# A decoder trunk with expert retrieval: where the retrieval's dots and adds stand between the dense work

## The chip, the cores and the metric

One core of a Trainium2 chip runs the kernel. The metric is the time of one execution on the device in microseconds, the median of several runs. TensorE (PE in the profile) does the matrix products and transposes, VectorE (DVE) the elementwise work and reductions, ScalarE (ACT) activations and copies out of PSUM, GpSimd (POOL) issues the row gathers, and SyncE (SP) issues the weight loads. Each engine takes its own instructions in order; engines are tied by semaphores.

## The reference

The input is 256 tokens of 1024 floats. Two layers run over them; each is

```
h   = rmsnorm(x);  proj = h @ w_in       # A q/k/v | B q/k/v | C c_q, c_kv, k_rope | 3 gates
y_a = dilated window attention           # 6 heads of 64
y_b = differential attention             # 4 heads, two softmax maps each
y_c = latent attention                   # 6 heads; rmsnorm(c_q) @ w_uq, rmsnorm(c_kv) @ w_ukv, rotary part
mix = sum_i sigmoid(gate_i) * (y_i @ w_branch_i)
x   = x + mix @ w_out
h2  = rmsnorm(x)
# retrieval: per token 8 heads x 16 picks out of 128*128 experts, by product keys
q   = h2 @ w_q;  top 16 of each half, top 16 of their 256 sums -> idx, gate = softmax(best)
x   = x + sum_e gate_e * gelu(u[idx_e] . h2) * v[idx_e]
```

After the layers x is normed once more and written out. All is float32. Each pick needs one row of u and one of v, 1024 floats each, that no other pick shares.

## The kernel before

The 256 tokens are two tiles of 128, one token to a partition. Four stages run one after the other: stage 0 and 1 are the tiles of layer 0, stage 2 and 3 those of layer 1. A stage has a first dense part (`dense_first`: norm, the input projections in chunks of 384 to 512 columns, transposes of queries and keys, the low-rank part, ten groups of attention) and a second one (`dense_second`: the three branches, w_out, the norm h2, the query product, and `route`, the search for the picks, which is VectorE's alone and takes it some 60 us).

The retrieval of a stage is spread over the stage after it, as work to fill VectorE's waits. `Retrieval(s, 0)` are 128 dots: `dot_step` (line 676) multiplies a gathered u row with h2, which ScalarE has copied into the PSUM tile `acc`, and sums it into `acts`. ScalarE then takes the gelu of `acts` (`gelu`, line 595), VectorE multiplies by the gates (`coefficients`, line 755). `Retrieval(s, 1)` are 128 adds of v rows: 96 are VectorE's (`add_step`, line 686: acc = row * coefficient + acc, each waits for the one before it), and those of two heads, `PE_HEADS`, are TensorE's (`add_rows`, line 1325: a product with a diagonal matrix of coefficients that ScalarE makes in `diagonals`), while VectorE is in `route`. `sums` (line 741) adds TensorE's part to x. The retrieval of stage 3 runs behind the last stage with nothing to fill but itself.

GpSimd gathers one row of each of the 128 tokens at a time into `rows`, a ring of 8 slots (line 463): 128 x 4 KB. It first copies the 16 indices of a head into `indexh` (line 452), then issues 16 gathers, each of which waits until VectorE or TensorE has used the row that stood in its slot. Most heads are written out, some run in a hardware loop of two heads (`gather_pairs`).

Where the dots and adds stand is written by hand: `fill.part(FILL[i])` places that many steps at a point of VectorE's program. Before, FILL = (10, 14, 12, 6, 6, 2): 10 dots ahead of the low-rank norms, 14 behind them, 12 behind the rotation, 6 behind each of the 12 steps of the attention loop (lines 845 to 858), 6 ahead of the branches, 2 behind each of their six halves, 2 ahead of h2 (line 962); then the coefficients, 32 adds, `route`, and 64 adds.

In ScalarE's `dense_first` one line a use stands in the order of TensorE's products: evac copies a bank of PSUM out. `root(s, 1, 2)` (line 532), the square root that the low-rank norms wait for (line 808), stands behind the copies of all a and b projections and behind `picks_exp`. The low-rank row itself is the first projection of the stage.

The weights come in 20 chunks a stage, 1.5 to 2.1 MB each, into three slots; SyncE issues a load as soon as the product that used the slot has ended (line 375). Gathers and weight loads share the transfer engines.

Of the kernel before, what the change touches and what calls it, by code (L numbers as in the profile page):

```python
# [19 lines left out]
U32 = mybir.dt.uint32  # L20
# [4 lines left out]
P = 128  # L25
# [16 lines left out]
HEADS, KEYS, TOPK = 8, 128, 16  # L42
# [61 lines left out]
FILL = (10, 14, 12, 6, 6, 2)  # L104
GATE_HALVES = (1, 2, 3, 4, 5, 6, 7, 8)
PE_HEADS = (2, 3)
# [19 lines left out]
def trunk(nc, x, rel_bias, w_in, g_mix, w_uq, g_cq, w_ukv, g_ckv, lam_vecs, g_subln, w_a, w_b, w_c, w_out, g_ffn,  # L126
          w_pq, keysT, peer_u, peer_v, g_final, ident_in, onehot_in, maskrow_in, count_in, rope_in, iota_in, out):
    table_dram = nc.dram_tensor("distance_bias", [BIAS_HEADS + 1, P, DISTS], F32, kind="Internal").ap()
    with ExitStack() as ctx:
# [60 lines left out]
        indexh = sb("indexh", [P, 2, TOPK], U32)  # L190
# [101 lines left out]
        index_copied = sem("index_copied")  # L292
# [5 lines left out]
        pool_steps = sem("pool_steps")  # L298
# [130 lines left out]
        def _(pool):  # L429
            def consumed(s, phase, head, n):  # L430


                if isinstance(head, int):
                    if head < 0:
                        s, phase, head = (s, 0, head + HEADS) if phase else (s - 1, 1, head + HEADS)
                    if phase and head in PE_HEADS:
                        pool.wait_ge(pe_rows_used, pe_rows(s, head) + n)
                        return
                    pool.wait_ge(rows_used, dve_rows(s, phase, head) + n)
                    return  # L440
                pool.wait_ge(rows_used, head * TOPK + (dve_rows(s, phase, 0) + n))

                pool.sem_inc(pool_steps, 1)

            def gather_head(s, phase, head, odd):

                known = isinstance(head, int)
                number = head + (s * 2 + phase) * HEADS

                if not known or number >= 2:  # L450
                    consumed(s, phase, head - 2, TOPK)
                nc.gpsimd.tensor_copy(indexh[:, odd, :], index[:, s % 2, bass.ds(head * TOPK, TOPK)])\  # L452
                    .then_inc(index_copied, 1)
                pool.wait_ge(index_copied, number + 1)
                if not known:
                    pool.sem_inc(pool_steps, 1)
                for k in range(TOPK):

                    if k >= RING:
                        consumed(s, phase, head, k + 1 - RING)  # L460
                    elif not known or number > 0:
                        consumed(s, phase, head - 1, k + 1 + TOPK - RING)
                    pool.indirect_dma_start(rows[:, k % RING, :], None, (peer_u, peer_v)[phase],  # L463
                                            bass.IndirectOffsetOnAxis(ap=indexh[:, odd, k:k + 1], axis=0))\
                        .then_inc(row_in[k % RING], 16)

            def gather_pairs(s, phase, first, end):
                with pool.Fori(first, end) as pair:
                    for odd in range(2):
                        gather_head(s, phase, pair * 2 + odd, odd)  # L470
# [3 lines left out]
            for s in range(STAGES):  # L474


                pool.wait_ge(index_ready.sem, index_ready.at(s, 0))
                for h in range(2):
                    gather_head(s, 0, h, h)
                gather_pairs(s, 0, 1, HEADS // 4)  # L480
                pool.wait_ge(index_ready.sem, index_ready.at(s, 1))
                gather_pairs(s, 0, HEADS // 4, HEADS // 2)

                for h in range(PE_HEADS[-1] + 3):
                    gather_head(s, 1, h, h % 2)
                gather_pairs(s, 1, (PE_HEADS[-1] + 3) // 2, HEADS // 2)
# [3 lines left out]
        def _(act):  # L490
# [18 lines left out]
            def dense_first(s):  # L509
# [14 lines left out]
                evac(s, AKT, kTA[:, :, now])  # L524
                evac(s, BQR, rowtmp[:, 0, :])
# [82 lines left out]
            def dense_second(s):  # L608
# [11 lines left out]
                if s > 0:  # L620
                    gelu(s - 1)
# [775 lines left out]
```

## Time and profile before

| | us |
|---|---|
| median of 3 runs | 2048.63 |
| lowest and highest | 2047.52, 2049.6 |
| the profiled execution | 2053.08 |
| its span, first to last instruction | 2051.2 |
| VectorE busy | 1491.2 |
| TensorE busy | 988.3 |
| GpSimd busy | 988.3 |
| ScalarE busy | 249.3 |

The profile is one execution. A stage can be told by VectorE's last add and the two additions of line 741: stage 1's retrieval work begins at 275 us, stage 2 begins at 718, stage 3 at 1200, the last retrieval at 1688. A row that ends in [x <-E line] says that the engine stood idle for x us ahead of the instruction, and what ended it. Idle time of an engine that nothing waits for costs nothing.

### The profile page before, as it was taken

To read this page: it belongs to the slowest core of one execution; us is meant where nothing else is said; L and a number is where in the kernel's file an instruction comes from. 1 tells how busy PE (TensorE), PEld (TensorE's weight loads), DVE (VectorE), ACT (ScalarE), POOL (GpSimd) and SP (SyncE) were. 2 spreads that over 40 slices of the span, in tenths; PEclk is the share of its full clock that TensorE was granted. 3 is DMA by queue.
4 is the path that set the end of the run, shared out by engine and by line. 5 is a ranking of instruction groups with operands and counts; after the bars stand their busy time and mean duration, and the time that the engine had idled before them with its cause. 6 is when DMAs were issued, how large, how long until landed. Compare 5 with 4: busy or idle time off the path is not lost.

```text
span 2051.2 us, 11941 instructions
## 1 busy us (share of the span) xinstructions
PE 988.3 (48%) x2670; PEld 487.7 (24%) x2670; DVE 1491.2 (73%) x2788; ACT 249.3 (12%) x539; POOL 988.3 (48%) x1092
## 2 busy tenths in 40 slices
PE   7688944636491085646655048463759000000910
PEld 4243522322240042223322024232324000000400
DVE  0032798885799936888589863888589989999188
ACT  1140111120110012111110011112011000000200
POOL 0000145453556624556356642555365566777574
PEclk9899977758696588767878569785879555555965
DMA  9875699999999999999998999999989899999997
GB/s 318 246 275 177 215 361 402 369 338 389 366 322 319 377 347 361 406 385 389 332 362 301 366 340 320 404 371 347 373 322 321 309 373 355 410 398 409 333 378 278
DMA packets 230609, 705.97 MB, mean 344 GB/s; under 512 B 18290, under 2 KB 38770, under 8 KB 230548
## 3 DMA queue, kind: packets, MB, share of 16 engines
q0 software_dynamic: 147456, 536.94, 69.5%
q1 hardware_dynamic: 83091, 168.35, 22.8%
q8 instruction: 22, 0.36, 0.1%
q14 instruction: 40, 0.32, 0.0%
HBM read 702.00 MB, written 3.21 MB: 344 GB/s over the span
## 4 chain that ended last, share of the span: by engine, by line
DVE 55%; PE 19%; DMA 16%; issue 5%; ACT 2%; POOL 1%; DVEq 1%; SPq 0%; POOLq 0%
DVE acc L686 21%; DVE rows L676 18%; PE proj L1128 12%; DMA rows<-peer_u,indexh 6%; DMA weights<-w_in 4%; DMA weights<-w_out 4%; DMA rows<-peer_v,indexh 3%; PE psT L1325 1%; PE proj L1150 1%; PE psO L1325 1%; PE psO L1272 1%; PE psT L1256 1%; DVE topi L999 1%; PE proj L1120 1%; DVE topi L992 1%
## 5 line engine op out<-in xcount | busy, mean ns | idle before, releaser
L463 POOL DMA_INDIRECT rows<-peer_u,indexh x512 | 482.9, 943 | 427.1 <-DVE rows L676 316.5
L463 POOL DMA_INDIRECT rows<-peer_v,indexh x512 | 491.0, 959 | 373.1 <-DVE acc L686 164.6
L676 DVE SCALAR_TENSOR_TENSOR rows<-rows,acc 128x1024 f32<-128x1024 f32 x512 | 602.2, 1217 | 37.2 <-DMA rows<-peer_u,indexh 31.2
L686 DVE SCALAR_TENSOR_TENSOR acc<-rows,coef,acc 128x1024 f32<-128x1024 f32 x376 | 484.4, 1288 | 105.6 <-DMA rows<-peer_v,indexh 59.8
L1128 PE MATMUL proj<-weights,hT 128*128 128x512 f32 (+2 forms) x752 | 347.1, 622 | 45.8 <-DMA weights<-w_in 21.7
L1325 PE MATMUL psT<-rows,attention 128*128 128x512 f32 x256 | 136.9, 618 | 393.6 <-DMA rows<-peer_v,indexh 393.6
L1128 PEld LDWEIGHTS proj<-weights,hT 128*128 128x128 f32 x752 | 155.5, 211 | 224.2 <-issue 165.0
L1325 PEld LDWEIGHTS psT<-rows,attention 128*128 128x128 f32 x256 | 50.2, 198 | 456.4 <-issue 370.7
L1150 PE MATMUL proj<-weights,hT 128*128 128x512 f32 x240 | 138.6, 730 | 0.0
L1325 PE MATMUL psO<-rows,attention 128*128 128x512 f32 x256 | 134.4, 607 | 0.0
L452 POOL COPY indexh<-index 128x16 uint32<-128x16 uint32 (+1 forms) x64 | 14.2, 222 | 245.1 <-DVE index L1050 244.8
L1120 PE MATMUL proj<-ident,hrow 128*128 128x128 f32 x64 | 12.2, 338 | 222.3 <-DVE hrow L771 211.7
L1256 PE MATMUL psT<-ident,attention 128*128 128x128 f32 x96 | 24.8, 368 | 136.9 <-DVE recip L910 62.7
L808 DVE RECIPROCAL stat<-stat 128x2 f32<-128x2 f32 x4 | 0.7, 166 | 114.5 <-ACT stat L506 114.5
L492 ACT ACTIVATE attention<-ident,coef 128x128 f32<-128x128 f32 x128 | 48.3, 398 | 257.8 <-PE psO L1325 253.2
L1150 PEld LDWEIGHTS proj<-weights,hT 128*128 128x128 f32 x240 | 55.4, 242 | 69.2 <-issue 68.0
L569 ACT ACTIVATE attention<-attention,negmax 128x128 f32<-128x128 f32 (+1 forms) x80 | 34.5, 447 | 298.8 <-DVE negmax L884 298.8
L1120 PE MATMUL proj<-ident,mixers 128*128 128x128 f32 x140 | 27.0, 330 | 83.3 <-DVE mixers L863 41.9
L1325 PEld LDWEIGHTS psO<-rows,attention 128*128 128x128 f32 x256 | 50.3, 196 | 64.7 <-issue 64.7
L1128 PE MATMUL proj<-weights,mixers 128*128 128x512 f32 x132 | 63.7, 645 | 1.9 <-ACT mixers L492 1.9
L951 DVE TENSOR_TENSOR xs<-proj,xs 128x512 f32<-128x512 f32 x8 | 5.5, 692 | 79.8 <-PE proj L1128 79.8
L1120 PEld LDWEIGHTS proj<-ident,hrow 128*128 128x128 f32 x64 | 9.0, 172 | 228.1 <-DVE hrow L771 202.8
(178 smaller groups left out, 1001.5 us busy)
## 6 DMA issues: line engine op xcount, KB each, us to landing
weights<-w_in SPq DMA_DIRECT2D x33, 2048.0 KB, 14.4
weights<-w_out SPq DMA_DIRECT2D x8, 2048.0 KB, 18.8
weights<-w_pq SPq DMA_DIRECT2D x8, 2048.0 KB, 14.4
weights<-w_in SPq DMA_DIRECT2D x10, 1536.0 KB, 14.9
rows<-peer_u,indexh POOLq DMA_INDIRECT x512, 7.1
rows<-peer_v,indexh POOLq DMA_INDIRECT x512, 5.9
rows<-w_in SPq DMA_DIRECT2D x3, 2048.0 KB, 16.7
weights<-w_c SPq DMA_DIRECT2D x4, 1536.0 KB, 12.1
```

The source lines that it names most:

```text
L463: pool.indirect_dma_start(rows[:, k % RING, :], None, (peer_u, peer_v)[phase], bass.IndirectOffsetOnAxis(ap=indexh[:, odd, k:k + 1], axis=0))\
L492: return nc.scalar.activation(dst, src, ACT.Copy, scale=scale)
L569: last = nc.scalar.activation(probs[:, b, m, 0:nk], logits[:, b, m, 0:nk], ACT.Exp, bias=negmax[:, b, m:m + 1], **acc)
L676: V.scalar_tensor_tensor(out=rows[:, slot, :], in0=rows[:, slot, :], scalar=1.0, in1=acc[:, :], op0=ALU.mult, op1=ALU.mult, accum_out=acts ...
L686: V.scalar_tensor_tensor(out=after, in0=rows[:, slot, :], scalar=coef[:, bass.ds(k, 1)], in1=before, op0=ALU.mult, op1=ALU.add).then_inc(r ...
L992: V.max_index(topi[:, j, 0:8], tops[:, j, 0:8], raw)
L999: noted(V.max_index(topi[:, j, 8:16], tops[:, j, 8:16], scores[:, j, :]))
L1120: last = nc.tensor.transpose(bank[0:rows_out, j * P:(j + 1) * P], src, ident[:, :])
L1128: last = nc.tensor.matmul(bank[:, 0:width], lhs[c], rhs[c], start=(c == 0), stop=(c == kc - 1))
L1150: last = nc.tensor.matmul(proj[bank_of(s, GATES[g])][:, :], hT[:, c, :], w[:, c, :], start=(c == 0), stop=(c == KC - 1))
L1256: last = nc.tensor.transpose(psT[:, at:at + P], probs[:, b, m, c * P:(c + 1) * P], ident[:, :])
L1325: last = nc.tensor.matmul(vsum[half][:, :], diags[:, j % DIAGS, :], rows[:, slot, half * BANK:(half + 1) * BANK], start=(j == 0), stop=(j ...
```

## The change

Four edits. (1) `root(s, 1, 2)` moves up in ScalarE's order, behind the copy of the a-keys. (2) The dots stand elsewhere: FILL = (12, 34, 10, 2), the 34 now behind the rotary key, and 2 at each of three places in an attention step, behind `masked`, `weigh` and `outputs`. So all 128 are done when attention ends; the gelu and the coefficients follow there. (3) What `dense_second` places between its steps are now adds, ADDS = (6, 3, 10, 4, 10), so that 48 stand ahead of routing; TensorE's heads are 3 and 4 in place of 2 and 3. (4) The 256 gathers of a stage are written out one by one, without loops, and read `index` itself; the copies into `indexh` go.

```diff
--- before.py
+++ after.py
@@ -101,9 +101,10 @@
 GROUPS = 10
-FILL = (10, 14, 12, 6, 6, 2)
+FILL = (12, 34, 10, 2)
+ADDS = (6, 3, 10, 4, 10)
 GATE_HALVES = (1, 2, 3, 4, 5, 6, 7, 8)
-PE_HEADS = (2, 3)
+PE_HEADS = (3, 4)
 PE_PICKS = len(PE_HEADS) * TOPK
 DIAGS = 8
 RING = 8
@@ -427,47 +425,25 @@
         @block.gpsimd
         def _(pool):
...
+            def consumed(s, phase, k):
+                head, n = divmod(k, TOPK)
+                if phase and head in PE_HEADS:
+                    pool.wait_ge(pe_rows_used, pe_rows(s, head) + n + 1)
+                else:
+                    pool.wait_ge(rows_used, dve_rows(s, phase, head) + n + 1)
+            def gather(s, phase, k):
+                if k >= RING:
+                    consumed(s, phase, k - RING)
+                elif phase:
+                    consumed(s, 0, PICKS + k - RING)
+                elif s > 0:
+                    consumed(s - 1, 1, PICKS + k - RING)
+                pool.indirect_dma_start(rows[:, k % RING, :], None, (peer_u, peer_v)[phase],
+                                        bass.IndirectOffsetOnAxis(ap=index[:, s % 2, k:k + 1], axis=0))\
+                    .then_inc(row_in[k % RING], 16)
             pool.wait_ge(proj_ready.sem, proj_ready.at(1, W_CHUNKS[W_EXTRA - 1][1]))
@@ -475,15 +451,13 @@
                 pool.wait_ge(index_ready.sem, index_ready.at(s, 0))
-                for h in range(2):
-                    gather_head(s, 0, h, h)
-                gather_pairs(s, 0, 1, HEADS // 4)
+                for k in range(PICKS // 2):
+                    gather(s, 0, k)
                 pool.wait_ge(index_ready.sem, index_ready.at(s, 1))
-                gather_pairs(s, 0, HEADS // 4, HEADS // 2)
-                for h in range(PE_HEADS[-1] + 3):
-                    gather_head(s, 1, h, h % 2)
-                gather_pairs(s, 1, (PE_HEADS[-1] + 3) // 2, HEADS // 2)
+                for k in range(PICKS // 2, PICKS):
+                    gather(s, 0, k)
+                for k in range(PICKS):
+                    gather(s, 1, k)
         @block.scalar
@@ -522,6 +496,7 @@
                 evac(s, AQT, qTA[:, :, :], scale=HD ** -0.5)
                 evac(s, AV, vA[:, t, :])
                 evac(s, AKT, kTA[:, :, now])
+                root(s, 1, 2)
                 evac(s, BQR, rowtmp[:, 0, :])
                 evac(s, BKR, rowtmp[:, 1, :])
                 evac(s, BQT, qTB[:, :, :], scale=HD ** -0.5)
@@ -529,7 +504,6 @@
                 evac(s, BKT, kTB[:, :, now])
                 if s > 0:
                     picks_exp(s - 1)
-                root(s, 1, 2)
                 evac(s, CT, cT[:, :, :])
                 evac(s, G0, gates[:, 0:BANK])
                 for i in range(2):
@@ -557,6 +531,8 @@
                     if 0 <= i - 1 < GROUPS:
                         transposed(s, i - 1, nk)
                 root(s, 2, 4)
+                if s > 0:
+                    gelu(s - 1)
             def exps(s, g, nk):
                 b = g % 2
@@ -617,8 +593,6 @@
                 root(s, 3, 1)
                 for i in range(2):
                     evac(s, H2T0 + i, hT[:, 4 * i:4 * i + 4, :])
-                if s > 0:
-                    gelu(s - 1)
                 for i in range(2):
                     evac(s, PQR0 + i, rowtmp[:, i, :])
                 for i in range(2):
@@ -811,10 +785,6 @@
                 V.scalar_tensor_tensor(out=cnorm[:, Q_RANK:], in0=crow[:, Q_RANK:Q_RANK + KV_RANK],
                                        scalar=stat[:, 9:10], in1=gckv[:, :], op0=ALU.mult, op1=ALU.mult)\
                     .then_inc(cnorm_ready.sem, 1)
-                fill.part(FILL[1])
-                if s > 0:
-                    picks_softmax(s - 1)
                 if s == 0:
                     dve.wait_ge(consts_in, 48)
@@ -836,6 +806,9 @@
                 V.tensor_copy(krow[:, :, HD:C_QK], krot[:, :].unsqueeze(1).to_broadcast([P, C_HEADS, ROPE]))\
                     .then_inc(krope_ready.sem, 1)
+                fill.part(FILL[1])
+                if s > 0:
+                    picks_softmax(s - 1)
                 for i in range(2):
                     dve.wait_ge(proj_free[bank_of(s, CQ0 + i)], freed(s, CQ0 + i))
                 q1, q2 = qrow[:, :, HD:HD + 16], qrow[:, :, HD + 16:C_QK]
@@ -845,8 +818,10 @@
                 for i in range(GROUPS + 2):
                     if i < GROUPS:
                         masked(s, i, t, nk)
+                    fill.part(FILL[3])
                     if 0 <= i - 1 < GROUPS:
                         weigh(s, i - 1, l, nk)
+                    fill.part(FILL[3])
                     if 0 <= i - 2 < GROUPS:
                         outputs(s, i - 2)
                     if i - 2 == 6:
@@ -863,6 +838,9 @@
                     last = V.scalar_tensor_tensor(out=yh, in0=yh, scalar=stat[:, 8 + h:9 + h], in1=gsub[:, :],
                                                   op0=ALU.mult, op1=ALU.mult)
                 last.then_inc(y_ready.sem, 1)
+                if s > 0:
+                    fill.rest()
+                    coefficients(s - 1)
             def masked(s, g, t, nk):
@@ -922,10 +900,10 @@
                         .then_inc(o_used.sem, 1)
-            def dense_second(s, dots, adds):
+            def dense_second(s, adds):
                 l, t = divmod(s, TILES)
                 dve.wait_ge(sig_ready.sem, sig_ready.at(s))
-                dots.part(FILL[4])
+                adds.part(ADDS[0])
                 for br in range(3):
                     for half in range(2):
                         cols = slice(half * BANK, (half + 1) * BANK)
@@ -942,8 +920,9 @@
                                 add.then_inc(mix_ready.sem, 1)
                             else:
                                 noted(add)
-                        dots.part(FILL[5])
+                        adds.part(ADDS[1])
                     settle()
+                adds.part(ADDS[2])
                 for half in range(2):
                     b = bank_of(s, WO0 + half)
                     xh = xs[:, t, half * BANK:(half + 1) * BANK]
@@ -954,9 +933,7 @@
                 if t == 0:
                     dve.wait_ge(ffn_params, 32 * (l + 1))
-                dots.rest()
-                if s > 0:
-                    dve.wait_ge(rows_used, dve_rows(s - 1, 1, 0))
+                adds.part(ADDS[3])
                 dve.wait_ge(root_ready.sem, root_ready.at(s, 3))
                 link(V.reciprocal(stat[:, 8:9], stat[:, 4:5]))
                 V.scalar_tensor_tensor(out=h2row[:, :], in0=xs[:, t, :], scalar=stat[:, 8:9], in1=gffn[:, :],
@@ -964,10 +941,7 @@
                 if s == 0:
                     first_norm(1)
-                if s > 0:
-                    coefficients(s - 1)
-                adds.part(PE_HEADS[0] * TOPK)
+                adds.part(ADDS[4])
                 for buf in range(2):
                     route(s, buf)
                 if s > 0:
@@ -1073,11 +1047,11 @@
             V.memset(headrow[:, :], 0.0).then_inc(headrow_zero, 1)
             V.memset(eps[:, :], EPS).then_inc(eps_set, 1)
             dense_first(0, Nothing())
-            dense_second(0, Nothing(), Nothing())
+            dense_second(0, Nothing())
             for s in range(1, STAGES):
                 dots, adds = Retrieval(s - 1, 0), Retrieval(s - 1, 1)
                 dense_first(s, dots)
-                dense_second(s, dots, adds)
+                dense_second(s, adds)
             picks_softmax(STAGES - 1)
             final_norm(0)
```

## Rows read from the trace of the kernel before

**Rows 1.** the page, bytes moved over the whole span

```profile
HBM read 702.00 MB, written 3.21 MB: 344 GB/s over the span
```

**Rows 2.** stretch: length, busy PE, PEld, DVE, ACT, POOL, PEclk, DMA, GB/s; last retrieval

```profile
1728.00:1740.00 12.00, 0.00 (x0) 0.00 (x0) 11.54 (x19) 0.00 (x0) 8.95 (x11) 0.50 1.03 410
```

**Rows 3.** the page's groups of instructions, VectorE's dots and adds

```profile
L676 DVE SCALAR_TENSOR_TENSOR rows<-rows,acc 128x1024 f32<-128x1024 f32 x512 | 602.2, 1217 | 37.2 <-DMA rows<-peer_u,indexh 31.2
L686 DVE SCALAR_TENSOR_TENSOR acc<-rows,coef,acc 128x1024 f32<-128x1024 f32 x376 | 484.4, 1288 | 105.6 <-DMA rows<-peer_v,indexh 59.8
```

**Rows 4.** the same view by stretch, the five phases of stage 2

```profile
718.00:820.00 102.00, 71.96 (x197) 36.81 (x197) 49.77 (x101) 19.12 (x34) 34.17 (x38) 0.83 0.95 354
820.00:940.00 120.00, 57.52 (x149) 29.46 (x150) 101.21 (x220) 18.74 (x52) 68.17 (x77) 0.68 1.01 391
940.00:1049.00 109.00, 63.68 (x172) 30.06 (x173) 75.09 (x91) 11.79 (x23) 52.23 (x56) 0.77 0.98 370
1049.00:1107.00 58.00, 56.49 (x128) 24.55 (x126) 55.86 (x217) 9.63 (x24) 34.04 (x35) 0.97 0.90 316
1107.00:1200.00 93.00, 0.00 (x0) 0.00 (x0) 83.66 (x67) 0.00 (x0) 60.39 (x68) 0.52 0.95 349
```

**Rows 5.** the same view, phases A to C of stage 3, then 1

```profile
1201.00:1304.00 103.00, 71.76 (x197) 36.69 (x197) 48.08 (x98) 19.12 (x34) 33.13 (x38) 0.85 0.93 338
1304.00:1431.00 127.00, 67.16 (x196) 38.28 (x196) 107.30 (x218) 22.92 (x52) 67.88 (x77) 0.70 0.97 368
1431.00:1537.00 106.00, 66.31 (x175) 31.45 (x176) 75.79 (x93) 12.04 (x24) 52.62 (x57) 0.77 0.93 350
...
275.00:320.00 45.00, 21.84 (x63) 10.73 (x63) 40.71 (x86) 6.92 (x15) 29.67 (x33) 0.73 0.95 359
320.00:454.00 134.00, 67.39 (x196) 38.16 (x196) 111.48 (x226) 22.81 (x52) 70.48 (x79) 0.70 0.98 371
454.00:567.00 113.00, 63.62 (x172) 30.12 (x173) 75.83 (x93) 11.79 (x23) 52.94 (x57) 0.76 0.99 372
```

**Rows 6.** VectorE's waits in stage 2 and, last, stage 3: total us, times, longest

```profile
DVE stat L808 <- ACT stat L506: 43.5, 1, 43.5
DVE xs L951 <- PE proj L1128: 20.6, 2, 10.5
...
DVE mixers L919 <- PE psO L1272: 6.4, 5, 1.5
...
DVE coef L755 <- ACT coef L595: 4.3, 1, 4.3
...
DVE stat L808 <- ACT stat L506: 46.3, 1, 46.3
```

**Rows 7.** busy time by stretch, inside phase A of stage 2

```profile
718.00:730.00 12.00, 5.94 (x14) 3.76 (x15) 10.39 (x18) 3.80 (x5) 4.74 (x6) 0.50 0.62 231
...
742.00:754.00 12.00, 9.86 (x34) 5.74 (x33) 0.00 (x0) 1.74 (x4) 0.00 (x0) 1.00 1.05 384
```

**Rows 8.** ScalarE in order of time, phase A of stage 2: start, us, instruction

```profile
753.07 0.48 ACT L492 ACTIVATE kTA<-proj 128x384 f32<-128x384 f32 x1
...
779.23 0.30 ACT L506 ACTIVATE stat<-stat,eps 128x2 f32<-128x2 f32 x1
```

**Rows 9.** VectorE in order of time, a dot while weights load

```profile
804.88 1.22 DVE L676 SCALAR_TENSOR_TENSOR rows<-rows,acc 128x1024 f32<-128x1024 f32 x1 [0.81 <-DMA rows<-peer_u,indexh]
```

**Rows 10.** ScalarE in order of time, the root of stage 1

```profile
286.84 0.29 ACT L506 ACTIVATE stat<-stat,eps 128x2 f32<-128x2 f32 x1 [18.86 <-DVE mixers L670]
```

**Rows 11.** ScalarE in order of time, the sigmoid of stage 2

```profile
926.90 2.76 ACT L612 ACTIVATE gates<-gates 128x3072 f32<-128x3072 f32 x1
```

**Rows 12.** VectorE, then ScalarE in order of time, stage 2: h2, first diagonals

```profile
994.22 1.28 DVE L962 SCALAR_TENSOR_TENSOR h2row<-xs,stat,gffn 128x1024 f32<-128x1024 f32 x1
...
1017.31 2.45 ACT L492 ACTIVATE attention<-ident,coef 128x128 f32<-128x128 f32 x8 [1.40 <-PE proj L1313]
```

**Rows 13.** GpSimd in order of time, last retrieval, a gather behind the copy

```profile
1789.03 0.97 POOL L463 DMA_INDIRECT rows<-peer_u,indexh  x1 [0.96 <-DVE rows L676]
```

More of the change, by code:

```diff
@@ L189, in trunk @@
         index = sb("index", [P, 2, PICKS], U32)
-        indexh = sb("indexh", [P, 2, TOPK], U32)
         acts = sb("acts", [P, PICKS])
@@ L290, in trunk @@
         index_ready = mark("index_ready", 2)
-        index_copied = sem("index_copied")
         rows_used = sem("rows_used")
@@ L297, in trunk @@
         pe_sum_used = sem("pe_sum_used")
-        pool_steps = sem("pool_steps")
         gelu_ready = mark("gelu_ready", 1)
@@ L429, in _ @@
         def _(pool):
[L430 to L470, printed above, removed]
+            def consumed(s, phase, k):
[4 more added lines that the diff above has]
+                    pool.wait_ge(rows_used, dve_rows(s, phase, head) + n + 1)
```

## The prediction

> **What bounds the kernel now.** I read the page from the top: the bytes moved, then the transfer rate by stretch, then VectorE's own waits. The 1,024 row gathers are 128 x 1024 x 4 bytes = 0.524 MB each, 537 MB of the 702 MB read; the mean is 344 GB/s [rows 1]. What the transfer engines can do is read in the last retrieval, where nothing but gathers of u rows runs: 410 GB/s, one row per 0.524/410 = 1.28 us [rows 2]. VectorE's dot takes 1.22 us and an add 1.29 us plus the 0.15 us to the next, since each add waits for the one before it [rows 3]. So a stretch of dots alone is held by the transfers, and a stretch of adds by VectorE: 64 adds fill the 93 us from 1107 to 1200, 1.44 us each, at 349 GB/s [rows 4].
>
> The bytes of a stage don't change. So I write a stage's time as its bytes at 410 GB/s plus what is lost: length x (1 - rate/410), for five phases. In stage 2 [rows 4]: A, up to the first mask of attention, 102 us at 354: 13.9 us lost. B, attention, 120 us at 391: 5.6. C, branches, w_out, query and the adds ahead of routing, 109 us at 370: 10.6. D, routing, 58 us at 316: 13.3. E, the adds behind it, 93 us at 349: 13.8. Sum 57 of 482 us. In stage 3 [rows 5] A loses 18.1, B 13.0, C 15.5 us; in stage 1 A 5.6, B 12.7, C 10.5. These are the only microseconds that a new order can win in the stages.
>
> What VectorE waits for in stage 2: 43.5 us for the root behind the low-rank norms, 20.6 for the product with w_out, 6.4 + 3.4 (the second is a smaller group like it) for attention's outputs, 4.3 for the gelu [rows 6]. In stage 3 the root wait is 46.3 us [rows 6]. Tempting as 43.5 + 46.3 us look, they aren't the gain: in most of that idle time the weights load at the full rate (742 to 754: 384 GB/s with VectorE at 0) [rows 7].
>
> **The change part by part.**
>
> Root behind the a-keys. ScalarE finishes the a-keys' copy at 753.07 + 0.48 and runs the root at 779.23, behind four more copies and the picks' exponential [rows 8]. Moved, VectorE goes on at about 754.5: of the 43.5 us 25 go and 16 remain (two more dots, 2.3 us, stand ahead of it). TensorE also loses the 5 us it now waits for the normed low-rank row. The gathers that now run against the weights take longer (a dot waits 0.81 us for its row when both run, so 2.05 us a row instead of 1.14 to 1.28 [rows 9]), and so does TensorE's chain, but the transfers are kept full. Phase A then does 56 dots instead of 36. 20 x 1.28 = 25.6 us more, less what is recovered. Of A's 13.9 us, 5 are at the stage's start (718 to 730 at 231 GB/s: the norm of the new tile, unchanged [rows 7]); of the other 9 I take 7. In stage 3 likewise 10 of 18.
>
> Stage 1 is different, and here the move costs. VectorE is in routing until 273 and arrives late: the root runs at 286.84, having waited 18.86 us, and by then ScalarE has emptied everything up to the b-keys [rows 10]. Moved up, this wait stands ahead of the b copies: queued behind it are the b-query and b-key rows, their transposes, the b-values and the picks' exponential, and behind those TensorE's b-value product. About 10 us of TensorE work (a product of 7 us and the transposes around it) move behind 289, and one weight chunk less is preloaded (2.1 MB, 5.1 us at 410 GB/s) in a stretch where the transfers had room. TensorE's delay is hidden by 34 dots in one piece (at least 34 x 1.28 = 44 us). The chunk isn't: phase A of stage 1 loses 4 us. In stage 0 no rows are gathered and the next thing TensorE waits for is weights: 0.
>
> Two dots behind each step of an attention group. Still 6 per step (72 in all), 10 + 72 instead of 12 + 72 in B, so no work is added. Now weigh(g) and outputs(g-1) stand side by side and TensorE's transposes and value products of the step lie bare between them: 9.8 us in stage 2 and about 18 in stages 1 and 3 (the same two groups). Two dots, 2.3 us, cover each wait but the longest (2.8 us). The first eight steps also load gate and branch weights and are at the transfer limit already, where a wait only changes its name; the last ones are VectorE's. I take 3 of 5.6 us in stage 2 and 5 of 13 in stages 1 and 3. The masks' scores now have 2 dots in place of 6 between outputs and mask as cover; TensorE needs about 3 us for what lies before them, so up to 1 us per step can come back; that is why I take no more.
>
> Dots end with attention, the gelu follows, adds fill phase C: 6, then 3 behind each of 6 halves, 10, 4 and 10, 48 in place of 20 dots and 32 adds. The gelu's wait of 4.3 us goes (its table load falls before the last dot). In its place stands the sigmoid, until now done long before: table load and 2.76 us [rows 11], so 4 us behind the gelu, of which some 3 stand bare before the first add. With y the end of the head norms (940 in stage 2): sigmoid until y + 3.3, 6 adds until y + 11.9, six halves of one or two 0.7 us operations with 3 adds behind each (2 x 5.0 + 4 x 5.75, less the last 4.3) make the mixed rows ready at about y + 41 us instead of y + 26 (966); TensorE is held by it, but its wait for w_out goes, since w_out has loaded by then. Ten adds cover TensorE's first product with w_out and half of the second: 20.6 us become some 8. h2 is ready at y + 70 instead of y + 56 (994.22 + 1.28 against 940). From h2 to the end of the routing products TensorE needs 22 us (ScalarE's diagonals start at 1017.31) [rows 12]; now 32 adds more than cover it, then 10 adds, 14.4 us, leave 8 us of VectorE idle: a new stall. Routing starts at y + 92 without contention; the transfers need 48 x 1.28 + 6 chunks = 88 to 94 us for the same stretch, so both limits meet, and I take y + 97 against y + 109. That is 12 us, of which 5 are four rows fewer: 7 recovered at best. For the collisions of weights and rows I take 3 in stage 2, 4 in stage 3, 2 in stage 1.
>
> Heads 3 and 4 to TensorE. As many rows; they run under routing as before (phase D unchanged, 0). Phase E has 48 adds instead of 64: 16 x 1.44 = 23 us shorter, and its loss falls by a quarter: 3.5 us; 3 in stage 1.
>
> Gathers written out. POOL's copy of the indices and its waits cost it about 0.9 us at every 16th gather: the gather at 1789.03 follows an idle 0.96 us and a copy, where 0.30 is usual [rows 13]. In the pure dots POOL needs 16 x 1.24 + 0.87 = 20.7 us per head and the transfers 20.5, so the gain there is 0 to 3 us in 128 dots; elsewhere eight rows in flight hide it. 0. The price of fetching more code: the trace doesn't show it; 14 of 16 heads are already written out per stage, so between 0 and the same 0.9 us per head, and I take 0.
>
> The last retrieval keeps its order (adds, TensorE's 32 rows, adds; 48 + 48 instead of 32 + 64): 0.
>
> Sum: stage 1: -4 + 5 + 2 + 3 = 6; stage 2: 7 + 3 + 3 + 3.5 = 16.5; stage 3: 10 + 5 + 4 + 3.5 = 22.5. Together 45 us. The profiled execution took 2053.1 us (span 2051.2 and 1.9 around it), so 2008; it stands 4.5 us over the median, 2048.6, so the median should be 2048.6 - 45 = 2004.
>
> The traced rate bears on a rule. Rows show 410 GB/s held for tens of microseconds [rows 2], while the stages average about 360. The Trainium skill (DMA: Bandwidth & Descriptors, Specifications) gives a limit of about 358 GB/s per core on the memory side and 435 GB/s for the fabric; by the first the stages would be full already and the order worth nothing. The trace contradicts the first figure.
>
> **Rivals.** (1) Transfers as good as full: whatever is kept busy in A to C is given back, because weights arrive later and TensorE's chain stretches with them. For it: 391 GB/s in B, 384 in A's idle. Left are E's 10 us and a little of B: 2037 us. Chance 0.14. By the Trainium skill's 358 GB/s (above) not even the 10 us would be left, 2049 us; the 410 GB/s of the rows leave that no chance of its own. (2) Stage 1's blocked ScalarE and the new bare waits (sigmoid, 8 us ahead of routing) take 20 of the 45: 2024. Chance 0.14. (3) More: A gives all but its start, B and C two thirds: 9 + 4 + 7 + 3.5 in stage 2, 13 + 9 + 10 + 3.5 in stage 3, 10 in stage 1, 2 in the tail: 71 us, 1978. For it: a full rate is seen wherever VectorE is fed. Chance 0.12. (4) Slower: in C the adds starve behind w_out and w_pq, and since mixed rows and h2 wait behind 24 and 38 adds, TensorE's chain waits too. At 1.44 us an add C ends at y + 97. A and B grow by about 11 us, E shrinks by 23, so C may grow to y + 121: 24 us over 38 adds, 0.63 more each. From 2.07 us per add the stage gets slower, just the contended 2.05 of [rows 9]. At half the rate (2.56) C is y + 140, +19 per stage: 2106 us. Against it: only 4 chunks load in this stretch. Chance 0.05.
>
> **How the numbers follow.** Forecast 0.55, rivals 0.14, 0.14, 0.12, 0.05. The forecast's own range is 1990 to 2018. To leave out no more than 0.2 the range takes in rivals 1 and 2 and half of 3: 1982 to 2038. A change within 0.2% (about what a measurement of this kernel can tell from none) is 2044.5 to 2052.7: the edge of rival 1 and part of 4, 0.04. Slower 0.04, faster 0.92.
>
> **What would show it.** Root wait 15 to 17 us in stages 2 and 3; its ScalarE instruction in stage 1 followed by the b copies at about 289. Attention's output waits under 1 us, waits for u rows in their place. First mask of stage 2 about 118 us behind the stage's start instead of 102. Routing at y + 97, led by a VectorE wait of some 8 us; 48 adds behind it in 69 us. Wrong if the wait for w_out stays near 20 us, if A stays under 370 GB/s, or if the adds of C stand over 1.9 us apart.

## The result, and the profile after

The changed kernel takes 1979.0 us (median of 4 runs, 1978.3 to 1980.5) against 2048.1 us for the kernel before: a ratio of 0.9654, 95% interval 0.9639 to 0.9670, 69 to 71 us less. Forecast were 2004 us and a range of 1982 to 2038; the time lies 3 us under the range. The profiled execution took 1980.5 us, its span is 1978.7 us.

The page, bytes moved, and its groups of VectorE's dots (now line 650) and adds (now line 660); they answer to [rows 1] and [rows 3]:

```profile
HBM read 702.00 MB, written 3.21 MB: 356 GB/s over the span
...
L650 DVE SCALAR_TENSOR_TENSOR rows<-rows,acc 128x1024 f32<-128x1024 f32 x512 | 611.4, 1217 | 94.4 <-DMA rows<-peer_u,index 87.3
...
L660 DVE SCALAR_TENSOR_TENSOR acc<-rows,coef,acc 128x1024 f32<-128x1024 f32 x376 | 484.3, 1288 | 124.7 <-DMA rows<-peer_v,index 86.5
```

The same bytes and the same instructions of the same length; the mean rate rose from 344 to 356 GB/s. VectorE waited 31 us in all for u rows before, now 87: what it waits for is the transfers.

Busy time by stretch (columns as in [rows 2]), the five phases of stage 2, then A to D of stage 1, then A to D of stage 3; they answer to [rows 4] and [rows 5]:

```profile
699.00:822.00 123.00, 75.04 (x197) 38.33 (x197) 74.90 (x141) 15.04 (x31) 52.53 (x56) 0.78 1.01 384
822.00:936.00 114.00, 54.89 (x149) 27.91 (x150) 101.92 (x220) 18.02 (x53) 68.44 (x73) 0.71 1.03 408
936.00:1029.00 93.00, 62.40 (x162) 29.04 (x164) 71.69 (x66) 10.59 (x15) 45.95 (x48) 0.80 1.01 387
1029.00:1088.00 59.00, 55.85 (x142) 24.73 (x138) 56.87 (x218) 12.08 (x32) 33.45 (x32) 1.00 0.96 352
1088.00:1158.00 70.00, 0.00 (x0) 0.00 (x0) 63.50 (x53) 0.00 (x0) 44.81 (x48) 0.51 0.94 345
...
278.00:365.00 87.00, 31.90 (x87) 15.76 (x87) 70.19 (x138) 9.77 (x21) 50.77 (x55) 0.66 0.98 376
365.00:477.00 112.00, 64.54 (x196) 35.90 (x196) 106.54 (x218) 21.40 (x53) 69.39 (x74) 0.74 1.03 408
477.00:571.00 94.00, 64.56 (x166) 29.61 (x168) 72.47 (x69) 11.06 (x15) 46.43 (x49) 0.76 1.01 387
571.00:630.00 59.00, 55.61 (x136) 24.48 (x134) 56.84 (x217) 12.08 (x32) 33.52 (x32) 1.00 1.00 380
...
1158.00:1277.00 119.00, 73.30 (x197) 37.58 (x197) 73.11 (x139) 15.04 (x31) 51.66 (x56) 0.82 1.01 384
1277.00:1391.00 114.00, 65.12 (x196) 36.08 (x196) 107.63 (x219) 21.43 (x53) 67.66 (x72) 0.74 1.03 408
1391.00:1485.00 94.00, 62.65 (x160) 29.01 (x161) 71.97 (x68) 11.03 (x15) 47.27 (x50) 0.77 1.00 388
1485.00:1545.00 60.00, 56.00 (x144) 24.88 (x140) 57.66 (x220) 12.08 (x32) 33.52 (x32) 1.00 0.81 276
```

Attention runs at 408 GB/s in each stage, the 410 of a pure gather. The stages shrank from 444, 482 and 488 us to 421, 458 and 457; stage 0 is 3 us longer and the last retrieval 2 us longer (stage 0 differs by as much among the kernels below, with the root up or down: its h2 starts between 190.5 and 194.8 us in all these traces). The phases in us, read from VectorE's instructions in order of time (the starts of the first mask, the head norms, the first search of `route`, the last index and the sums):

| | A | B | C | D | E |
|---|---|---|---|---|---|
| stage 1 before / after | 53.9 / 86.9 | 124.7 / 111.3 | 113.5 / 94.4 | 59.6 / 59.7 | 92.1 / 69.1 |
| stage 2 before / after | 101.9 / 122.7 | 118.4 / 112.7 | 110.1 / 94.1 | 59.4 / 59.7 | 92.6 / 69.1 |
| stage 3 before / after | 104.5 / 119.9 | 125.2 / 112.6 | 106.4 / 94.8 | 59.6 / 59.7 | 92.0 / 69.5 |

VectorE's waits in stage 2 (total us, times, longest), the answer to [rows 6]:

```profile
DVE rows L650 <- DMA rows<-peer_u,index: 37.3, 47, 1.5
DVE stat L782 <- ACT stat L480: 20.4, 1, 20.4
DVE acc L660 <- DMA rows<-peer_v,index: 13.0, 21, 0.8
DVE acc L660 <- issue: 3.2, 2, 3.0
DVE tops L963 <- PE sc L1287: 3.0, 1, 3.0
```

The root wait is 20.4 us instead of 43.5, the waits for w_out, for attention's outputs and for the gelu are gone. The two new ones that the prediction named are there: 3.0 us behind the coefficients, for the sigmoid (the view names no releaser; ScalarE's sigmoid ends at 939.01 and the add starts at 939.10), and 3.0 us ahead of routing. In order of time, VectorE in phase C of stage 2: the first add, an add of the ten ahead of w_out, the last add and the first search:

```profile
939.10 1.29 DVE L660 SCALAR_TENSOR_TENSOR acc<-rows,coef,xs 128x1024 f32<-128x1024 f32 x1 [3.05 <-issue]
...
984.97 1.29 DVE L660 SCALAR_TENSOR_TENSOR acc<-rows,coef,acc 128x1024 f32<-128x1024 f32 x1 [0.76 <-DMA rows<-peer_v,index]
...
1024.51 1.29 DVE L660 SCALAR_TENSOR_TENSOR acc<-rows,coef,acc 128x1024 f32<-128x1024 f32 x1 [0.60 <-DMA rows<-peer_v,index]
1028.84 0.30 DVE L963 MAX8 tops<-sc 128x8 f32<-128x128 f32 x1 [3.04 <-PE sc L1287]
```

### The profile page after: what moved, and what is told of

The parts are those of the page before. It is cut to its first block, busy times and chain, and to the rows that moved or that the text cites. A ratio compares the mean times of both kernels' runs of the same rounds, so it can differ in the third digit from the quotient of the medians.

```text
span 1978.7 us, 11143 instructions
## 1 busy us (share of the span) xinstructions
PE 984.6 (50%) x2670; PEld 483.3 (24%) x2670; DVE 1495.1 (76%) x2788; ACT 239.4 (12%) x531; POOL 974.5 (49%) x1028
## 4 chain that ended last, share of the span: by engine, by line
DVE 49%; DMA 27%; PE 15%; issue 6%; POOL 1%; ACT 1%; DVEq 1%; SPq 0%
DVE acc L660 19%; DMA rows<-peer_u,index 17%; DVE rows L650 14%; PE proj L1102 9%; DMA rows<-peer_v,index 5%; DMA weights<-w_in 4%; PE psT L1299 1%; POOL rows L444 1%; PE proj L1124 1%; PE psO L1299 1%; DVE topi L973 1%; DVE topi L966 1%; DVE gates L1019 1%; DVE gates L1017 1%; DVE gates L1020 1%
## 5 line engine op out<-in xcount | busy, mean ns | idle before, releaser
L444 POOL DMA_INDIRECT rows<-peer_u,index x512 | 481.1, 940 | 627.1 <-DVE rows L650 316.3
L650 DVE SCALAR_TENSOR_TENSOR rows<-rows,acc 128x1024 f32<-128x1024 f32 x512 | 611.4, 1217 | 94.4 <-DMA rows<-peer_u,index 87.3
L444 POOL DMA_INDIRECT rows<-peer_v,index x512 | 493.2, 963 | 359.4 <-DVE acc L660 230.7
L660 DVE SCALAR_TENSOR_TENSOR acc<-rows,coef,acc 128x1024 f32<-128x1024 f32 x376 | 484.3, 1288 | 124.7 <-DMA rows<-peer_v,index 86.5
L1102 PE MATMUL proj<-weights,hT 128*128 128x512 f32 (+2 forms) x752 | 341.9, 615 | 56.9 <-DMA weights<-w_in 47.2
L1299 PE MATMUL psT<-rows,attention 128*128 128x512 f32 x256 | 132.5, 599 | 309.2 <-DMA rows<-peer_v,index 307.4
L1102 PE MATMUL proj<-weights,mixers 128*128 128x512 f32 x132 | 70.3, 685 | 14.5 <-DVE attention L914 10.5
L1094 PE MATMUL proj<-ident,mixers 128*128 128x128 f32 x140 | 26.8, 324 | 74.2 <-ACT mixers L466 43.3
L1230 PEld LDWEIGHTS psT<-ident,attention 128*128 128x128 f32 x96 | 13.1, 169 | 149.0 <-DVE recip L888 56.8
L466 ACT ACTIVATE mixers<-proj 128x512 f32<-128x512 f32 (+3 forms) x44 | 23.1, 537 | 166.7 <-PE proj L1102 165.4
L1094 PE MATMUL proj<-ident,gates 128*96 128x128 f32 x48 | 10.9, 387 | 64.4 <-DVE gates L800 62.9
## 6 DMA issues: line engine op xcount, KB each, us to landing
weights<-w_pq SPq DMA_DIRECT2D x8, 2048.0 KB, 26.8
weights<-w_c SPq DMA_DIRECT2D x4, 1536.0 KB, 12.4
```

Source lines behind the costliest of these rows:

```text
L466: return nc.scalar.activation(dst, src, ACT.Copy, scale=scale)
L650: V.scalar_tensor_tensor(out=rows[:, slot, :], in0=rows[:, slot, :], scalar=1.0, in1=acc[:, :], op0=ALU.mult, op1=ALU.mult, accum_out=acts ...
L660: V.scalar_tensor_tensor(out=after, in0=rows[:, slot, :], scalar=coef[:, bass.ds(k, 1)], in1=before, op0=ALU.mult, op1=ALU.add).then_inc(r ...
L1094: last = nc.tensor.transpose(bank[0:rows_out, j * P:(j + 1) * P], src, ident[:, :])
L1102: last = nc.tensor.matmul(bank[:, 0:width], lhs[c], rhs[c], start=(c == 0), stop=(c == kc - 1))
L1230: last = nc.tensor.transpose(psT[:, at:at + P], probs[:, b, m, c * P:(c + 1) * P], ident[:, :])
```

## The experiments

Ratios are to the kernel before, timed on the same chip in turn; a difference of two ratios times 2048 us is what an edit is worth. The theory under test is that of the prediction: a wait costs only the transfer time that stays unused in it. Its rival: a wait of VectorE costs its length. The interval of a ratio is about 0.002 to either side, 4 us, so what an edit is worth by two of them is known to some 5 us.

**Each edit undone, and the third alone.**

```diff
 # u_root: in ScalarE's dense_first
                 evac(s, AKT, kTA[:, :, now])
-                root(s, 1, 2)
...
                 if s > 0:
                     picks_exp(s - 1)
+                root(s, 1, 2)
 # u_split: in VectorE's attention loop
                         masked(s, i, t, nk)
-                    fill.part(FILL[3])
                     if 0 <= i - 1 < GROUPS:
                         weigh(s, i - 1, l, nk)
-                    fill.part(FILL[3])
...
-                    fill.part(FILL[3])
+                    fill.part(3 * FILL[3])
```

u_loop puts `gather_head` with its copies and the u gathers' loops back. b_dots is all three of these undone at once, so what is left is the new places of dots and adds and TensorE's heads 3 and 4.

> The changed kernel with the low-rank root back behind the b copies and the picks' exponential. Transfers theory (my prediction): in the wait that returns the weights load at close to the full rate, so only what phase A recovered is lost, 7 us in stage 2, 10 in stage 3, and 4 come back in stage 1: +13 us, 1992 (1986 to 2000). Waits theory: VectorE's idle time is the price, 20.4 us per wait in the changed kernel against 43.5 and 46.3 before, so +49 us, 2028.

Measured: 1991.0 us, ratio 0.9702 (0.9685 to 0.9719), so the root's place is worth 0.0048 x 2048 = 10 us. Phase A is 131.7 and 133.7 us in stages 2 and 3 instead of 122.7 and 119.9, and 81.5 instead of 86.9 in stage 1; B and C gain back 5 us. VectorE's wait is 46.0 us in stage 2 and 48.1 in stage 3, 53 us more than in the changed kernel, as expected of either theory, but they cost 10. In the same two phases A its waits for u rows are 22 us instead of 52: 30 us of waiting only changed their name.

> The changed kernel with the six dots of an attention step in one piece at its end again. My prediction took 3 + 5 + 5 us for the split: 1992. But phase B got 6, 13 and 13 us shorter: if the split alone did that, the waits for attention's outputs (9.8, 17 and 18 us) return and it takes about 2010.

Measured: 2003.8 us, 0.9771 (0.9753 to 0.9789): the split is worth 24 us. B is 122.6, 114.9 and 124.4 us again, and the waits for attention's outputs are back, here in stage 1 of this kernel:

```profile
DVE mixers L895 <- PE psO L1244: 12.6, 5, 2.8
DVE mixers L893 <- PE psO L1244: 4.1, 4, 1.2
```

> The changed kernel with GpSimd's copies of the indices again, the u gathers' loops too (the v gathers stay without loops, as TensorE's heads now stand where the loop's count can't follow). My prediction: 0 to 3 us, 1979 to 1982. Rival: the 0.9 us at every 16th gather counts wherever VectorE waits for a u row; the changed kernel waits 87 us in all for them, so up to 24 heads of u x 0.9 = +22 us, 2001.

Measured: 1980.3 us, 0.9651 (0.9630 to 0.9672), equal to the changed kernel within the interval. GpSimd's extra 0.9 us per head costs nothing that can be measured, so the rival of 22 us falls; that the eight rows in flight hide it is the prediction's explanation, and no run with fewer slots tests it.

> The kernel before with the third edit alone: dots end with attention, gelu and coefficients there, adds in the second dense part, heads 3 and 4 to TensorE. Phase C then runs by its chain, 94 us instead of 109, 113 and 106, and E is 23 us shorter, while A and B get 20 dots more (25.6 us). By my sum 9 + 10 = 19 us faster than before, 2029; if the chain of C is worth what the changed kernel shows (16, 19, 12 us shorter less 5 each for four rows fewer) it is 31 + 8 = 39 us, 2009.

Measured: 2021.7 us, 0.9859 (0.9840 to 0.9877): 29 us, halfway between the two sums. C is 94.9, 93.8 and 93.8 us, E 69.1 to 69.5; A and B together are 27.3, 25.6 and 25.3 us longer, just the 20 rows at 1.28 us.

**The first and the second edit alone**, and two kernels with less work for VectorE. b_root and b_split make in the kernel before the moves that u_root and u_split take back.

> The kernel before with the first edit alone: the low-rank root behind the a-keys. Transfers theory: the weights fill most of the idle time anyway, so -7 - 10 + 4 = 13 us, 2037 to 2039. Waits theory: each of the two long waits (43.5, 46.3 us) shrinks to some 18 us, so 50 us, 2001. The undoing in the changed kernel cost 10 to 12 us; if the edits don't share their gain this one gives the same.

Measured: 2042.9 us, 0.9973 (0.9962 to 0.9984): 5.5 us. Of the 43.5 us in stage 2 the root wait has lost 24, of the 46.3 in stage 3 26, and another wait has come in both (11.4 us in stage 3), for the projected queries of the low-rank part, since only 14 dots stand behind the root there and not 34 (VectorE's waits, stage 2 of this kernel):

```profile
DVE stat L808 <- ACT stat L506: 19.6, 1, 19.6
...
DVE gates L827 <- ACT gates L492: 15.6, 1, 15.6
```

So 50 us less waiting for the root in two stages moved the time by 5.5, and the waits theory (2001) misses by 42 us. But the case isn't a clean one: 27 of the 50 us came back as the other wait. In this trace phase A is 6.2 and 13.0 us shorter in stages 2 and 3, and stage 1 is 4.6 us longer; the trace as a whole is 12.5 us shorter than the one before, because that one was taken 4.5 us above its median and this one 2.4 below. u_root, where the wait comes back and nothing else does, is the better measure.

> The kernel before with the second edit alone: the six dots of an attention step as 2, 2 and 2. The undoing cost 24 us. If the waits for attention's outputs are the whole of it (9.8, 17.4, 18.5 us) and nothing else hides them, it gives the same here, 2027; by my prediction's reasoning, that the first eight steps are at the transfer limit, 13 us, 2038.

Measured: 2024.4 us, 0.9879 (0.9863 to 0.9896): 25 us, as much as the undoing cost. Waits of 9.8, 17.4 and 18.5 us, 46 in all, were worth 25: in these the transfers ran partly idle. Attention of stages 1 and 3 of this kernel, to be read against B in [rows 5]:

```profile
320.00:444.00 124.00, 64.65 (x196) 36.59 (x196) 113.04 (x226) 23.11 (x52) 72.00 (x80) 0.71 1.03 407
1287.00:1404.00 117.00, 64.93 (x196) 36.60 (x196) 109.14 (x220) 23.27 (x52) 70.05 (x79) 0.73 1.03 408
```

407 and 408 GB/s where 371 and 368 stood. And in the kernel before, the same view for the first eight of attention's twelve steps and for the last four, in stage 1 and in stage 3, then the first eight of stage 2:

```profile
328.50:414.00 85.50, 58.05 (x152) 29.81 (x152) 73.18 (x148) 12.84 (x36) 44.74 (x51) 0.78 0.99 379
414.00:454.00 40.00, 9.34 (x44) 8.35 (x44) 33.05 (x71) 9.97 (x16) 22.00 (x25) 0.59 0.95 350
...
1305.00:1391.00 86.00, 56.12 (x152) 28.67 (x152) 74.14 (x149) 12.95 (x36) 45.52 (x51) 0.80 0.99 382
1391.00:1431.00 40.00, 11.04 (x44) 9.61 (x44) 32.22 (x70) 9.97 (x16) 21.91 (x26) 0.50 0.92 337
...
820.00:900.00 80.00, 52.29 (x124) 24.96 (x124) 67.85 (x146) 9.89 (x36) 45.13 (x50) 0.76 1.02 400
```

```diff
 # n_dots: dot_step while VectorE is in the attention loop; n_adds: add_step in the same way ahead of route
+                n = BANK if narrow[0] else D
-                V.scalar_tensor_tensor(out=rows[:, slot, :], in0=rows[:, slot, :], scalar=1.0, in1=acc[:, :],
+                V.scalar_tensor_tensor(out=rows[:, slot, 0:n], in0=rows[:, slot, 0:n], scalar=1.0, in1=acc[:, 0:n],
```

> The changed kernel with the dots inside the attention loop over 512 of the 1024 columns (the other half of each sum is left out; rows are gathered whole). A dot there takes some 0.6 us less, 72 of them 39 us per stage. If attention in the changed kernel is held by the transfers (408 GB/s), its length stays within 4 us of 111 to 113 us and the time within 12 us of 1979; if it is held by VectorE it is some 35 us shorter per stage, 1880.

Measured, one run: 1974.3 us. Attention takes 110.7, 112.0 and 111.7 us, 0.6 to 0.9 less than in the changed kernel, with VectorE 35 us less busy; its waits in attention of stage 1 took the difference (3.6 us for u rows in the changed kernel):

```profile
DVE rows L652 <- DMA rows<-peer_u,index: 37.8, 48, 2.0
DVE mixers L901 <- PE psO L1250: 1.0, 2, 0.7
```

The time is 5 us under the changed kernel's median where 12 were allowed and 100 would have spoken for VectorE. So attention is held by the transfers; VectorE's dots there cost next to nothing.

> The changed kernel with the 48 adds ahead of routing over 512 of the 1024 columns (half of each of these sums is left out; rows are gathered whole). An add takes 0.6 us less, so VectorE's own work there shrinks by 29 us per stage. If phase C (93 to 94 us) is held by transfers it shrinks by at most 11 us (48 rows and the four chunks of w_out and the query weights are 33.6 MB, 82 us at 410 GB/s), 33 us in all, 1946; if by the chain of VectorE and TensorE, by 20 us or more per stage, 1919.

Measured, one run: 1968.5 us. C is 91.6, 90.2 and 89.8 us, 2.8 to 5.0 shorter with VectorE 25 us less busy in stage 1. VectorE's adds hold this phase at most in a small part; what is left is shared by the transfers (389 to 395 GB/s) and TensorE's chain from w_out to routing, which these runs don't part.

**Is it VectorE that holds attention when the dots are in one piece?**

> The changed kernel with the six dots in one piece, the dots inside the attention loop over 512 of the 1024 columns (the other half of each sum is left out; rows are gathered whole). In one piece attention takes 122.6, 115.0 and 124.4 us. If that is VectorE's own time plus its waits behind TensorE, the 39 us less per stage show, down to what the transfers need: 111 to 113 us in each stage, 1980. If attention is held there by the chain through TensorE, whatever the dots take, it stays at 2004.

Measured, one run: 1981.0 us, attention 112.4, 111.6 and 113.1 us. It does: with shorter dots the unsplit order comes to within 1 us of the changed kernel's attention. TensorE's chain isn't the limit there; it was VectorE's dots plus its waits, in one line.

**Two steps further.** root_late_1 takes the first edit back in stage 1 alone (`if s != 1` at the new place, `if s == 1` at the old one); pe3 has PE_HEADS = (3, 4, 5); the last kernel has both.

> The changed kernel with the root back at its old place in stage 1 alone, where it has to wait for VectorE that is still in routing. With the root moved phase A of stage 1 took 87 us, in the two kernels with all roots back 81.6 us. By my prediction 4 us faster, by these phases 5: 1974 to 1975. Rival: A's difference is given back in B, 1979.

Measured: 1973.9 us, 0.9623 (0.9604 to 0.9641): 5 us by the medians, 6 by the ratios, whose intervals just touch. Phase A of stage 1 is 81.4 us.

> The changed kernel with three heads for TensorE (3, 4, 5) and two, 32 adds, behind routing. TensorE takes 1.6 us a row with VectorE idle or in routing: 48 rows are 77 us, then 32 adds 46 us: 123 us for D and E in place of 129, three times; in the last retrieval 77 us in place of 32 rows (51) and 16 adds (23), +3. So -14 us, 1965. Rival: TensorE, busy longer, starts the next stage late, but its first work there waits for VectorE's norm anyway; if rows for TensorE come slower than 1.75 us each, the gain is gone: 1979.

Measured: 1975.1 us, 0.9623 (0.9601 to 0.9644): 4 us by the medians and 6 by the ratios, whose intervals overlap a little, instead of 14. D and E of a stage are 126 us, 2.6 to 3.2 less, and the last retrieval is 2.8 us longer. What was mis-sized is TensorE's row. TensorE's products with v rows in stage 1 of this kernel (duration min/median/max, first and last start):

```profile
L1299 PE MATMUL psT<-rows,attention x96: 592/592/667, 573.8 to 655.0; 128*128 128x512 f32 x96
L1299 PE MATMUL psO<-rows,attention x96: 592/592/593, 574.7 to 655.9; 128*128 128x512 f32 x96
```

48 rows in 82.7 us are 1.72 us each, not 1.6. No trace here shows 1.6: in the kernel before, too, 32 rows took 57 us, 1.78 each. At 1.72 the break-even of 1.75 that was named beforehand is almost reached.

> Both of the last edits: root of stage 1 at its old place and three heads for TensorE. They stand in different phases (A of stage 1; E), so their gains against the changed kernel add: 5 + 4 = 9 us, 1970. If the third head only moves the transfers' load into the next phase A, it is 1974 as without it.

Measured: 1970.3 us, 0.9601 (0.9586 to 0.9616): as far as can be told, the gains add (9 us by the medians, 11 by the ratios). It is the fastest kernel here that leaves nothing out, 0.4% under the changed one, and its interval lies clear of that one's.

## Why the prediction was right and where it was wrong

The frame held: bytes at 410 GB/s plus what is lost. Worked out for both traces at the borders of the table of phases, the lost time (length less bytes at 410 GB/s) is, in us before / after (sums from unrounded values):

| | A | B | C | D | E |
|---|---|---|---|---|---|
| stage 1 | 5.9 / 7.2 | 12.4 / 0.6 | 10.4 / 5.2 | 14.0 / 4.5 | 12.5 / 10.8 |
| stage 2 | 13.9 / 7.8 | 5.7 / 0.5 | 10.5 / 5.1 | 13.5 / 8.4 | 13.7 / 11.0 |
| stage 3 | 18.2 / 7.6 | 13.0 / 0.5 | 15.4 / 5.1 | 14.0 / 19.6 | 14.7 / 11.2 |
| regained | 15.4 | 29.6 | 20.8 | 8.9 | 7.8 |
| forecast | 13 | 13 | 9 | 0 | 10 |

**The root's place.** Forecast 7 + 10 - 4 = 13 us; measured by undoing 10, in phase A 9.0, 13.8 and -5.4. Right in mechanism, stage 1's cost too: root_late_1 gets it back, and the weight chunk that is loaded later is seen, since stage 0 moves 246 GB/s in 278 us with the root moved and 254 with it undone (u_root), 2 MB less. The wait left is 20.4 us, not 16: the a-keys come 3 us later into the stage (TensorE waits 4.9 us for a weight load ahead of them, 1.8 before), and VectorE comes only 0.7 us later, not 2.3. The first mask stands 123 us into stage 2 where 118 were named.

**Dots in twos: the step that failed.** The prediction took 3, 5 and 5 us of the 5.6, 12.7 and 13.0 that B lost, because "the first eight steps also load gate and branch weights and are at the transfer limit already". In stages 1 and 3 they weren't: their first eight steps ran at 379 and 382 GB/s and lost 6 us in each stage, about as much as the last four at 350 and 337. Nearly all of it came back: B runs at 408 GB/s, 13.4, 5.7 and 12.6 us shorter, and the edit is worth 24 to 25 us. The figure that would have told it was on the table: a phase of 134 us at 371 GB/s can't be at its limit in two thirds of its steps unless the rest is far below. (Those 134 us begin 8.5 us ahead of the first mask; from the mask on it is 124.7 us. And with the mask as the border, as in the count of A's dots, B holds 72 dots before and after; the 10 + 72 and 12 + 72 of the prediction count ten and twelve of A's again.) The limit nearly holds in stage 2 (400 GB/s), where the masks are half as wide, and there the lost time was smaller too.

**Adds in phase C: the other step.** The chain was worked out to y + 92, the transfers' need to 88 to 94, and y + 97 taken; measured are 94.4, 94.1 and 94.8. Then "for the collisions of weights and rows I take 3 in stage 2, 4 in stage 3, 2 in stage 1" cut the result once more, for no row: 9 us, where C regained 5.2, 5.4 and 10.3. The collisions exist (0.76 us ahead of an add at 984.97, 13.0 us of waits for v rows in stage 2), and C still runs at 387 to 388 GB/s. Also, 109 us was used as C's length in every stage, though stage 1 took 113.5.

**D was called unchanged**, and its length is (59.7 us). But C got 46.5 us shorter in three stages and regained 21 of them; the others are bytes that it no longer moves, fewer rows and 6.5 MB of weights. These now load under routing, 4.0 MB in stage 1 and 2.5 in stage 2, where not one weight load ran before. In the kernel before, D of stages 1 and 3, to be read against 380 and 276 GB/s:

```profile
567.00:626.00 59.00, 56.86 (x128) 24.72 (x126) 56.87 (x217) 9.63 (x24) 33.52 (x35) 0.96 0.89 313
...
1537.00:1597.00 60.00, 53.37 (x124) 23.23 (x122) 57.60 (x221) 9.38 (x24) 33.33 (x35) 0.98 0.87 310
```

D regained 9.5 and 5.1 us in stages 1 and 2 and lost 5.7 more in stage 3, which has no stage behind it. No term of the sum had this. b_dots, the new places alone, shows the same: C regains 23.5 us in its trace, D 7.3 and E 9.0, stage 0 and the last retrieval are 6 us longer, and the ratio gives 29 us where the sum had 19.

**E and the heads**: 23 us shorter in each stage, as forecast; of lost time 7.8 us instead of 10. **Gathers written out**: 0, as forecast. **The last retrieval**: 356.1 us before, 357.7 after, forecast unchanged.

**The sum.** Forecast 13 + 13 + 9 + 0 + 10 = 45. By the table the stages regained 82.5; stage 0 and the last retrieval lose 10 us more than before, 5 of them for the weight chunk, which leaves 72.6, the difference of the two traces. B was taken 17 us too small, C 12 and D 9. Measured one by one the edits give 10 + 24 + 29 - 1 = 62, together 71 by the ratio; with some 5 us of interval on each of the four, these 9 us may be noise, and so may the difference between the root's 5.5 us with 14 dots behind it and 10 with 34.

Of the rivals the third, "B and C two thirds", gave 1978, with a chance of 0.12. It was given too little, but that it lies 1 us from the measured time is partly luck: B came back almost whole, C by three fifths, A by 17 us in stages 2 and 3 where it had 22, and it too had nothing for D. Transfers as good as full didn't happen. Of the contended adds a part did: adds that follow each other directly stand 1.4 to 2.1 us apart in C of stage 2, 1.7 on average, and the waits for rows come to 0.3 us an add, half of the 0.63 from which on the stage would have lost. Attention ran at 408 GB/s over 112 to 114 us in each of three stages, with one core running. The cap of about 358 GB/s per core in the Trainium skill (DMA: Bandwidth & Descriptors, Specifications), which stands there as a memory stack's rate divided by its two cores, is exceeded by that.

## What to carry to other kernels

Price a wait by what the scarce resource doesn't do in it, not by its length: 53 us more of waiting for the root, in which the weights load at 384 GB/s, cost 10 us, and 46 us of waits in attention, which ran at 368 to 391 GB/s, were worth 25. Once the lost time of each phase is written down and the chain behind it worked out, a further discount needs a row of its own; "at the limit already" is a rate of a stretch, to be looked up for just these steps. And look at fixed-length phases with room (here routing) as places into which transfers can move when a neighbour shrinks.

## What the runs showed of the hardware

The transfer engines hold 408 GB/s for 112 us with row gathers of 4 KB and weight loads mixed, as much as with gathers alone (410). A 2 MB load of w_pq lands 26.8 us after its issue (median) in the changed kernel and 14.4 before, and in phase C TensorE waits for no weight load (15 to 16 us for h2 instead; before, 4 to 8 us for w_out): what lands late is not what is waited for. TensorE's row is two products of 128x512 float32, and each stands in the trace as two matrix multiplications of 592 ns with a weight load each. They overlap: one starts every 0.43 us, so a row costs 1.72 us, at the full clock, 2.4 GHz (1.00 in the column of phase D).
